# Row-wise taps, a premultiplied pooling weight and a reordered first quarter in a Hyena and pooling block

## The edit

The last u projection of a quarter (`cc` = 1, v) is copied out, centred, tapped and multiplied row by row (`u_last`). x0's first group goes ahead of the first half's transposes, the other three behind them. `pool_weight` multiplies pooling's two weights (input projection, group matrix) in each quarter, so that the pooling input is projected straight to the group's outputs, bias and scale are applied in the copy of the banded sum, and `pool_out` keeps only the gate's projection. In the first quarter the network's third layer and the filters come later. `x0_conv(q, 1)` goes from behind round 2 to behind the pooling products. `pool_program` keeps its order and its wait on `x_cv`.

```diff
 # TensorE
+            def pool_weight(q):
+                e.wait_ge(ld_wl, 16 * (q + 1))
+                e.wait_ge(ld_pw, 16 * (q + 1))
+                for i in range(4):
+                    if q:
+                        e.wait_ge(x_ev, 8 * q + i + 1)
+                    else:
+                        e.wait_ge(k_ev, 13 + i)
+                    for h in range(2):
+                        js = slice((2 * i + h) * 128, (2 * i + h + 1) * 128)
+                        m = group(bank(4 + i)[:, 256 * h:256 * (h + 1)], [(wl[:, k, js], pwt[:, k, :]) for k in range(2)])
+                    m.then_inc(p_w, 1)
...
             def pool_out(q, ks):
...
-                    group(bank(b0), [(wz[:, dl, j, :], hTr[:, j, r]) for j in range(8)]).then_inc(p_z, 1)
-                    if k >= 2:
-                        e.wait_ge(p_pt, n - 1)
-                    group(bank(b0 + 1), [(pwt[:, c, dc], pool[:, c, r * 512:(r + 1) * 512]) for c in range(2)]).then_inc(p_o, 1)
+                        e.wait_ge(p_sz, n - 3)
+                    group(bank(4 + k % 4), [(wz[:, dl, j, :], hTr[:, j, r]) for j in range(8)]).then_inc(p_z, 1)
...
                 if q == 0:
                     u_proj(0, 0, 0)
+                    filt(4)
+                    filt(5)
+                    u_proj(0, 0, 1)
                     filt(6)
                     filt(7)
-                    u_proj(0, 0, 1)
                     u_proj(0, 1, 0)
                     u_proj(0, 1, 1)
+                    x0_proj(0, 0, range(1))
+                    u_transpose(0, 0)
+                    x0_proj(0, 0, range(1, 4))
                     for ch in range(16):
                         time_filter(0, ch)
...
                     u_proj(q, 1, 1)
-                x0_proj(q, 0, range(4))
-                u_transpose(q, 0)
+                    x0_proj(q, 0, range(1))
+                    u_transpose(q, 0)
+                    x0_proj(q, 0, range(1, 4))
+                pool_weight(q)
                 u_transpose(q, 1)
                 cosines(q, 0)
 # ScalarE
+            def u_last(q):
...
+                for r in range(4):
...
+                    e.activation(out=prow(pbv, r), in_=bank(r), func=AF.Identity,
+                                 bias=bin_sb[:, chunk:chunk + 1], scale=1.0).then_inc(u_ev, 1)
+                    e.wait_ge(u_ev, 8 * g + 5 + r)
+                    e.activation(out=av[:, 512 * r:512 * (r + 1)], in_=prow(pbv, r), func=AF.Identity,
+                                 bias=cb_sb[:, chunk:chunk + 1], scale=cw_sb[:, 24 + chunk:25 + chunk]).then_inc(u_c0, 1)
...
-                x_evac(q, 0, range(4))
+                    u_last(q)
+                    x_evac(q, 0, range(1))
+                    u_copy(q, 0)
+                    x_evac(q, 0, range(1, 4))
+                u_copy(q, 1)
+                pool_weight_copy(q)
                 x_center(q, 0)
-                u_copy(q, 0)
-                u_copy(q, 1)
                 copy_c(q, 0)
 # VectorE
+            def u_last(q):
...
+                e.wait_ge(u_c0, c + 2)
+                tap(1, prow(pbv, 0), w0)
+                tap(0, prow(pbv, 1), w2)
...
+                product(1)
...
+                tap(3, pbv[:, 1:513], w2)
+                e.wait_ge(u_cv, n + 8)
+                product(3)
...
                     u_conv(q, 1, 0)
-                    u_conv(q, 1, 1)
-                    u_product(q, 1)
+                    u_last(q)
...
                     spectrum(q, fc)
                     back(q, fc)
-                    if fc == 2:
-                        x0_conv(q, 1)
                 pool_product(q, range(2, 8))
+                x0_conv(q, 1)
                 gate_product(q, 1, range(4))
 # SyncE
-            e.dma_start(out=yp[:, 2:6, :], in_=yps_d[2:6].rearrange("j p t -> p j t")).then_inc(ld_yp, 16)
+            e.dma_start(out=yp[:, 4:6, :], in_=yps_d[4:6].rearrange("j p t -> p j t")).then_inc(ld_yp, 16)
             e.wait_ge(p_yp, 32)
-            e.dma_start(out=yp[:, 0:2, :], in_=yps_d[0:2].rearrange("j p t -> p j t")).then_inc(ld_yp, 16)
+            e.dma_start(out=yp[:, 0:4, :], in_=yps_d[0:4].rearrange("j p t -> p j t")).then_inc(ld_yp, 16)
 # GpSimd
                 if q + 1 < 4:
-                    e.wait_ge(p_in, 8 * (q + 1))
+                    e.wait_ge(p_w, 4 * (q + 1))
                     load_pool_in(q + 1)
                     e.wait_ge(x_cv, 8 * (q + 1))
                     load_u(q + 1)
```

More of the change, by code:

```diff
@@ L38 @@
 POOL_WINDOWS = (2, 4, 8, 16)
+LAST = (1, 0, 2, 3)
 def host_constants():
@@ L116, in build_program @@
     pw_d = din("pool_w", [4, 256, 256])
+    wpt_d = din("w_pool_in", [8, 128, D])
     pbs_d = din("pool_bs", [128, 16])
@@ L130, in build_program @@
     out_d = nc.dram_tensor("out", [L, D], F32, kind="ExternalOutput").ap()
-    win_v, who_v, wpo_v, wout_v = (w.rearrange("b p k -> p b k") for w in (win_d, who_d, wpo_d, wout_d))
+    win_v, who_v, wpo_v, wout_v, wpt_v = (w.rearrange("b p k -> p b k") for w in (win_d, who_d, wpo_d, wout_d, wpt_d))
     with ExitStack() as st:
@@ L201, in build_program @@
         h_o, h_g, h_sg, h_tp, h_mg = (sem(n) for n in ("h_o", "h_g", "h_sg", "h_tp", "h_mg"))
-        p_bs, p_in, p_ie, p_bd, p_be, p_o, p_z, p_sz, p_pt, p_yp = (
-            sem(n) for n in ("p_bs", "p_in", "p_ie", "p_bd", "p_be", "p_o", "p_z", "p_sz", "p_pt", "p_yp"))
+        p_bs, p_w, p_we, p_in, p_ie, p_bd, p_be, p_z, p_sz, p_yp = (
+            sem(n) for n in ("p_bs", "p_w", "p_we", "p_in", "p_ie", "p_bd", "p_be", "p_z", "p_sz", "p_yp"))
         g_o, g_g, g_sg, g_m1 = (sem(n) for n in ("g_o", "g_g", "g_sg", "g_m1"))
@@ L297, in build_program @@
         pool = PW[:, 4096:8192].rearrange("p (k t) -> p k t", k=2)
-        wl = PW[:, 8192:10240].rearrange("p (b j n) -> p b j n", b=2, j=8)
+        wl = PW[:, 8192:10240].rearrange("p (k d) -> p k d", k=2)
+        wpl = pt_sb[:, :].bitcast(BF16).rearrange("p (j d) -> p j d", j=8)
         wz = PW[:, 10240:12288].rearrange("p (b j n) -> p b j n", b=2, j=8)
@@ L306, in build_program @@
         yhq = AR[:, A_T + 14336:A_T + 18432].rearrange("p (k t) -> p k t", k=2)
-        def pt(n):
-            return pt_sb[:, (n % 2) * 512:(n % 2 + 1) * 512] if n % 4 < 2 else arf(A_B + 12296 + 1024 * (n % 2), 512)
         def prow(pb, r):
@@ L413, in sync_program @@
                         e.dma_start(out=itab(r), in_=itab_d[r]).then_inc(ld_it[r], 16)
-                    e.wait_ge(p_o, 8 * q)
+                    e.wait_ge(p_w, 4 * q)
                     e.dma_start(out=dlt, in_=delt_d[:, 256 * q:256 * (q + 1)].partition_broadcast(128)[:, 0, :]).then_inc(ld_dlt, 16)
@@ L502, in time_filter @@
                         e.wait_ge(i_yh, 8 * q)
-                    else:
-                        e.wait_ge(f_arg, 8)
                 if n >= 4:
                     e.wait_ge(k_ev, n - 3)
+                else:
+                    e.wait_ge(x_ev, n + 1)
                 group(bank(4 + ch % 4), [(HA[:, ts], WB[:, 0:512]), (HA[:, ts], WB[:, 512:1024]),
@@ L526, in u_transpose @@
                     e.wait_ge(u_ev, 16 * (q + 1))
-                for g in range(4):
-                    n = 4 * (2 * q + cc) + g
+                for i in range(4):
+                    n = 4 * (2 * q + cc) + i
+                    g = LAST[i] if cc else i
                     e.wait_ge(u_mul, n + 1)
@@ L532, in u_transpose @@
                     for k in range(4):
-                        t = e.transpose(out=bank_bf(g)[:, k * 128:(k + 1) * 128],
+                        t = e.transpose(out=bank_bf(i)[:, k * 128:(k + 1) * 128],
                                         in_=ut(cc)[:, (4 * g + k) * 128:(4 * g + k + 1) * 128], identity=ident[:, :])
@@ L541, in x0_proj @@
                         e.wait_ge(ld_wx, 32 * (q + 1))
-                        e.wait_ge(k_ev, 16 * (q + 1))
+                        if q:
+                            e.wait_ge(k_ev, 16 * (q + 1))
+                        else:
+                            e.wait_ge(f_arg, 8)
                     if cc == 1:
@@ L551, in z_proj @@
                     n = 4 * (2 * q + cc) + r
-                    e.wait_ge(x_ev, n + 1)
                     if cc == 1:
+                        e.wait_ge(x_ev, n + 1)
                         e.wait_ge(p_be, 8 * q + 5 + r)
+                    else:
+                        e.wait_ge(p_we, 4 * q + r + 1)
                     group(bank(4 + r), [(wx[:, 1, cc, j, :], hTr[:, j, r])
@@ L611, in inverse @@
                             e.wait_ge(ld_it[r], 16 * (q + 1))
-                        if s == 4 or s == 6:
-                            e.wait_ge(p_sz, 8 * q + 7 + (s == 6))
-                            e.wait_ge(p_pt, 8 * q + 7 + (s == 6))
+                        if s >= 4:
+                            e.wait_ge(p_sz, n + 1)
                         pairs = []
@@ L626, in pool_in @@
                     if k == 0:
-                        e.wait_ge(ld_wl, 16 * (q + 1))
+                        e.wait_ge(p_we, 4 * (q + 1))
                     if k < 4:
```

(154 more changed lines are left out.)

1 line of the change is left out of this document (removed).

## The program it belongs to

```python
h = rms_norm(x, g_norm)
proj = h @ w_in + b_in                       # 1024 -> 8192 columns
uc = centred_short_conv(hy_in, conv_w, conv_b)   # 3 taps along the sequence
x0, x1, v = uc[..., :D], uc[..., D:2*D], uc[..., 2*D:]
k_fwd, k_bwd = implicit_filters(...)         # small sine network, 3 layers, times a decay
v = bidir_long_conv(v * x1, k_fwd, k_bwd, hyena_d)   # by FFT of 4096
out_h = (v * x0 * silu(hy_z)) @ w_hyena_out
# pooling: 4 groups of 256 channels, windows 2, 4, 8, 16; pooled = window mean - itself
y = einsum('blgc,gcd->blgd', pooled, pool_w) + pool_b
out_p = (y * pool_scale * silu(pl_z)) @ w_pool_out
x = x + (gates[0] * out_h + gates[1] * out_p) @ w_out
return rms_norm(x, g_final)
```

## Baseline

| | before |
|---|---|
| median of 3 runs | 1057.27 us (1057.12 to 1210.77) |
| profiled execution, its own time | 1055.1 us |
| its span on the slowest core | 1053.5 us |
| TensorE busy / VectorE / ScalarE / GpSimd | 959.2 / 680.9 / 449.1 / 74.2 us |
| chain that ended last | TensorE 61%, VectorE 20%, issue 9%, ScalarE 6%, DMA 3% |
| 60 to 132 us (first quarter up to its cosines) | TensorE busy 36.0 of 45 us at clock 0.89, then 20.8 of 27 at 0.82 |
| 384 to 469 us (inverse, u, filters of a later quarter) | TensorE busy 83.4 of 85 us, VectorE 69.3 |
| 492 to 555 us (spectrum rounds of that quarter) | TensorE busy 58.8 of 63 us, VectorE 59.9 |
| 753 to 774 us (end of the last quarter) | TensorE busy 17.7 of 21 us, DMA share 1.02, 230 GB/s |

### Its profile

One profiled execution on the slowest core, in us unless ns is written; L12 is line 12 of the kernel. 1 busy time (PEld: TensorE's weight loads), 2 busy tenths in 40 slices (PEclk: granted clock), 3 DMA queues, 4 the chain that ended last, 5 costly groups with the idle time before them and its releaser, 6 DMA issues.

```text
span 1053.5 us, 15692 instructions; the slowest of 8 cores (1049.4 to 1053.5 us)
## 1 busy us (share of the span) xinstructions
PE 959.2 (91%) x5553; PEld 542.8 (52%) x5600; DVE 680.9 (65%) x797; ACT 449.1 (43%) x666; POOL 74.2 (7%) x107
## 2 busy tenths in 40 slices
PE   2577799999989989989999998998989999999996
PEld 0433378744458754447774445875444444444443
DVE  1966849996858999684999685899811211212376
ACT  4857733355652443763335565234322122121243
POOL 3100000000000000000000000000000001333200
PEclk9998899999989999999999998999999999999999
DMA  8901211177021156421117802104693407022096
GB/s 267 240 3 21 40 41 61 21 200 195 15 47 43 39 160 139 124 32 41 61 21 201 195 15 46 60 22 154 148 243 115 81 1 160 1 33 48 21 301 238
DMA packets 34084, 102.50 MB, mean 97 GB/s; under 512 B 3731, under 2 KB 5589, under 8 KB 31960
## 3 DMA queue, kind: packets, MB, share of 16 engines
q1 hardware_dynamic: 20526, 77.40, 22.9%
q0 software_dynamic: 12896, 23.60, 14.0%
q10 hardware_dynamic: 586, 0.50, 0.2%
HBM read 109.35 MB, written 15.73 MB: 119 GB/s over the span
## 4 chain that ended last, share of the span: by engine, by line
PE 61%; DVE 20%; issue 9%; ACT 6%; DMA 3%; DVEq 0%; ACTq 0%; POOLq 0%; SPq 0%
PE ps L468 60%; DVE s_AR L1348 3%; DVE s_AR L1317 3%; DMA s_PW<-yps 2%; DVE s_AR L1340 1%; DVE s_AR L1330 1%; DVE s_AR L1328 1%; ACT s_AR L938 1%; DVE s_AR L1309 1%; DVE s_AR L1310 1%; DVE s_AR L1339 1%; PE ps L479 1%; ACT s_AR L834 1%; DVE s_AR L1307 1%; DMA s_AR<-filt_w 1%
## 5 line engine op out<-in xcount | busy, mean ns | idle before, releaser
L468 PE MATMUL ps<-s_AR 128*128 128x256 bf16 (+1 forms) x2290 | 353.3, 311 | 13.7 <-ACT s_AR L938 5.6
L468 PEld LDWEIGHTS ps<-s_AR 128*128 128x128 bf16 x2304 | 226.7, 99 | 132.2 <-issue 20.3
L468 PE MATMUL ps<-s_HT,s_AR 128*128 128x512 bf16 x1024 | 236.8, 384 | 9.5 <-ACT s_AR L918 5.7
L468 PE MATMUL ps<-s_HT,s_PW 128*128 128x512 bf16 x768 | 174.2, 379 | 7.8 <-ACT s_PW L1021 6.8
L468 PEld LDWEIGHTS ps<-s_HT,s_AR 128*128 128x128 bf16 x1024 | 101.1, 99 | 134.2 <-issue 16.9
L1242 DVE SCALAR_TENSOR_TENSOR s_AR<-s_AR,s_cw 128x1536 f32<-128x1536 f32 x96 | 118.9, 1280 | 26.2 <-ACT s_AR L932 20.9
L468 PEld LDWEIGHTS ps<-s_HT,s_PW 128*128 128x128 bf16 x768 | 74.8, 98 | 94.7 <-issue 8.7
L1420 DVE TENSOR_TENSOR s_AR<-ps,s_AR 128x512 bf16<-128x512 f32 x32 | 22.1, 692 | 91.7 <-PE ps L468 91.7
L1427 DVE TENSOR_TENSOR s_AR<-ps,s_AR 128x512 f32<-128x512 f32 x32 | 22.1, 691 | 88.5 <-PE ps L468 88.5
L468 PE MATMUL ps<-s_PW,s_AR 128*128 128x512 bf16 x246 | 59.0, 379 | 2.6 <-DMA s_PW<-yps 2.2
L1232 DVE TENSOR_TENSOR s_AR<-ps,s_AR 128x512 bf16<-128x512 f32 x64 | 41.8, 690 | 28.5 <-PE ps L468 28.2
(11 more groups left out here) (118 smaller groups left out, 1018.0 us busy)
## 6 DMA issues: line engine op xcount, KB each, us to landing
s_AR<-ftab SPq DMA_DIRECT2D x32, 512.0 KB, 3.3
s_AR<-itab SPq DMA_DIRECT2D x16, 1024.0 KB, 11.7
s_AR<-x SPq DMA_DIRECT2D x16, 512.0 KB, 17.3
s_PW<-w_in POOLq DMA_DIRECT2D x16, 512.0 KB, 8.8
s_PW<-x SPq DMA_DIRECT2D x16, 512.0 KB, 5.7
out<-s_PW SPq DMA_DIRECT2D x16, 512.0 KB, 3.7
s_AR<-w_in POOLq DMA_DIRECT2D x8, 512.0 KB, 14.1
yhs<-s_AR SPq DMA_DIRECT2D x4, 1024.0 KB, 6.1
```

What stands on the lines that cost most here:

```text
L468: last = e.matmul(out, lhsT=l, rhs=r, start=(start and i == 0), stop=(stop and i == len(pairs) - 1))
```

## A guess before measuring

In steady quarters TensorE was taken to bound the kernel, except the spectrum stage, carried by VectorE's chain. Gains of 21 us and losses of 34 gave 1057 - 21 + 34 = 1070; predicted 1069 us, range 1050 to 1084.

## On the chip

Slower: a run takes 0.98% more time than it did.

| | before | changed |
|---|---|---|
| median | 1057.19 us (4 runs) | 1067.32 us (4 runs, 1066.37 to 1068.72) |
| ratio to before | | 1.0098, 95% interval 1.0078 to 1.0118 |
| span of the profiled execution, slowest core | 1053.5 us | 1066.3 us |
| span of the fastest core | 1049.4 us | 1051.1 us |
| TensorE busy | 959.2 us | 952.4 us |

The kernel is about 1% slower, although TensorE has less to do. The highest time before, 1210.77 us, is a disturbed run of a kind that came up in the experiments too (1158 to 1223 us, the four cores of one die at a granted clock of 0.80 to 0.90) and that the ratios leave out. First the page of the changed kernel, and its loads of weights: they answer to the earlier trace rows.

What follows compares the result with a forecast made beforehand.

Steps and rivals of the forecast that it cites:

- The load of u's weights: Ahead of the next u projection: late load makes TensorE wait 4 to 8.5 us, plus 2.5 us slow clock; 25 us lost.
- The slabs behind the last quarter: Behind the last quarter: the first weight slab waits for the moved taps, and with it all slabs; about 9 us lost.
- Three later transitions to the cosines: Around the last transposes: new order covers the first wait and most slow clock; about 3.2 us a quarter gained.
- pooling's output product: Ahead of the inverse: 3.5 us of product goes, but only 1 us shows, as the inverse needs VectorE's last Y.
- The first quarter reaches its cosines 7 us sooner: In the first quarter, idle 15 of 72 us: cosines reached 7 us sooner; 8 us entered in the sum of gains.

## Review

### Why the prediction was right

The main cause of the measured outcome: the change moved the taps of x0's second half behind the pooling products, and with them the event that lets the next quarter's u weights and the first output slab be loaded into the place of x0's padded rows. With the taps alone put back the kernel took 1038.4 us, against 1067.3 as changed and 1058.5 before. So the move costs 28.9 us (31 by the ratios to the kernel before, which was timed again beside that run), the rest of the change gains 20 us, and the kernel ends 1% slower (1.0098). The prediction had 1069 us, in a range of 1050 to 1084.

Point by point:

- *The load of u's weights, released some 28 us later, makes TensorE wait 4 to 8.5 us in each of three quarters and lowers its clock behind it; 25 us.* Right in mechanism, too large in size: 8.5 us a quarter were put down (some 6 of waiting, 2.5 of slow clock), 6.9 came. The profiled core waited 5.0 to 5.2 us three times, with 1.7 to 1.9 us of slow clock after each. With only x1's weights loaded early, into another tile, and VectorE's order left late as it was, the kernel took 1046.6 us: 20.7 us less. In that run VectorE's products and filters came as late as before and TensorE did not wait ahead of u, so VectorE's own lateness was not the cost there.
- *The slabs behind the last quarter, 9 us.* Measured 7.2 us: with the taps put back in the last quarter alone the kernel took 1060.1 us. The gap between the inverse's start and the first gate projection grew by 6.9 us, from 15.0 to 21.9. Some 1.2 us of it would have come without the slab: VectorE finished the products that this projection also needs 16.0 us behind the inverse's start, where it had been 14.8. The prediction did not name this.
- *Three later transitions to the cosines gain 3.2 us each: the wait of 2.76 us ahead of the transposes goes, 1.8 us of weight product are paid, and the slow clock is gone.* The wait and the slow clock went as said (24 matmuls in 2.78 us instead of 4.36). With the 1 us that the next point gives, 4.2 us a quarter were forecast; the period of a quarter fell from 170.8 to 167.2 us with the taps put back, 3.6 us, or 10.7 instead of 12.6 in all.
- *Of the 3.5 us of pooling's output product that go, only 1 us shows, because the inverse needs VectorE's last combined spectrum (its last Y), and that hangs on the first pooling gate.* Right: the stretch from the gate projections (`z_proj`) to the inverse fell from 24.17 to 23.35 us, and TensorE now waits 2.5 us there for VectorE, with the taps late or not. VectorE stands idle 5.3 us until the first gate is there. The 2.5 us are still to be had, by a later place for that first pooling product; this wasn't tried.
- *The first quarter reaches its cosines 7 us sooner.* They began at 132.1 us before and at 126.9 in the changed kernel's profiled core, 5.2 us; on the profiled core of the run with the taps put back, at 124.7, 7.4 us. There the first inverse began 9.6 us sooner than before (227.5 against 237.0 us), where 8 us were put down for the whole quarter. One wait there was not foreseen: the weight product waited 2.5 and 1.2 us for the group matrix, whose load is released only by the last decay.

What the gains and losses add up to: forecast 21 of gain and 34 of loss, measured 20 and 29. That the gain came out so near is partly luck: the first quarter gave 1.6 us more than forecast and the other three together 1.9 us less. The loss was the term mis-sized, by 5 us: both u loads had landed some 10 us after the first was issued, near the short end of the 8.8 to 14.1 us that the forecast took from the kernel before. In the kernel before, with only the taps moved, the four waits for weights came to 25.0 us and the kernel took 1090.9 us: there the same move cost 32 us.

The Trainium skill, Perfetto Trace Analysis, says in its section Optimization Strategy that a gap which repeats on the engine that should be saturated can mean that there isn't enough room in SBUF or PSUM for the next tile. The trace agrees: the gap of 5 us came back every 174 us on TensorE, and giving half the weights another place ended it.

### What to carry to other kernels

Before moving an operation, even one off the critical chain, list what waits for its semaphore, on every engine: here four instructions, 5 us together, on a non-critical path were also the release of a buffer, and the loads behind it needed 10 us that nobody had left free. Issue time and landing time have to be read together: the loads landed faster after the change (9.0 us instead of 14.1) and were still too late. And where several waits end one idle time, check the engine that the profile names against its own finishing time before believing it.

### What the runs showed of the hardware

With the late loads on the critical path, the cores of one execution lay further apart. In the profiled executions the spans lay between 1049.4 and 1053.5 us before, between 1051.1 and 1066.3 as changed, between 1030.3 and 1034.5 with the taps alone put back, and between 1074.5 and 1089.4 with only the taps late. Over the executions that the ratios use, the fastest and the slowest core were 4 to 9 us apart in the kernel before (14 in one of them), 14 to 16 as changed, 4 to 8 with the taps put back and 11 to 15 with only the taps late. In the changed kernel core 0 waited for u's weights and the slab 11.7 us in all and spanned 1051.1 us, core 2 waited 23.1 us and spanned 1066.3. Why one core's loads land sooner than another's was not tested.

How the clock behaved behind a wait of TensorE: behind 5.0 us, 32 matmuls took 8.75 us instead of 7.07 (granted clock 0.61 from 598 to 602 us, 0.98 from 602 to 608, so it rose from the lower of its two levels, 1.2 GHz, back to 2.4); behind 2.76 us and 1.37 us close together, 24 smaller ones took 4.36 instead of 2.78; behind 1.64 us alone they ran at full clock. Waits of about 3 us went both ways: on core 0 3.24 us were followed by 9.92 us for the 32, on core 7 3.56 us by 7.07, but there the inverse just before, behind a wait of 2.42 us, had taken 15.66 us instead of 13.97. So the price of a wait in the middle can't be told from its length alone.

In the six profiled executions the granted clock, as a mean over the whole span, lay between 0.954 and 0.992 of full speed on every core, with all eight cores busy and TensorE busy some 90% of the span.
